# Last expert batch without a next gather, dummy matmuls in its waits, down weights in 8 KB runs, late constants from another queue

### What is the reference?

```python
def hier_moe(x, norm_g, w_grp, b_grp, w_exp, b_exp, w_gate, w_up, w_down):
    h = rms_norm(x, norm_g).reshape(-1, D_MODEL)
    ...
    comb = (one_hot(expert_id, N_EXPERTS) * wts[..., None]).sum(axis=1)   # tokens x 32

    def step(acc, params):
        wg, wu, wd, c = params            # (1024, 256), (1024, 256), (256, 1024)
        y = (jax.nn.silu(h @ wg) * (h @ wu)) @ wd
        return acc + c[:, None] * y, None
    acc, _ = lax.scan(step, jnp.zeros_like(h), (w_gate, w_up, w_down, comb.T))
    return x + acc.reshape(shp)
```

### Which lines change?

The last batch of each layer is written out behind the loops (on TensorE the last pair), with counts one lower for the loops. In it the next gather, the turning of its rows and what ScalarE and VectorE do for them are left out. Four dummy matmuls stand in the gather's place, and three ahead of the wait for the last batch's gate and up weights. The down weights are laid out with two neighbouring rows on a partition (one run of 8 KB) in place of two rows 128 apart (two runs of 4 KB); the turn of the hidden values takes every second column to fit. The 14 small loads of constants that later stages need move from ScalarE's queue, after the first norm, to SyncE's queue, behind the output projection's weights.

```diff
+WARM_FINAL, WARM_LANDING = 4, 3
...
                 else:
-                    w = moe_w_down.rearrange("l e (k p) n -> (l e) p k n", p=P)
+                    w = moe_w_down.rearrange("l e (p k) n -> (l e) p k n", k=KF)
...
             out_units(U_EV_OUT, ev_w_out)
+            late_loads()
             nb = moe_units(0)
...
-                def batch(p, odd, first=False):
+                def batch(p, odd, first=False, final=False):
...
                         pe.wait_ge(hid_ready[l], b)
+                    if final:
+                        keep_warm(WARM_LANDING, 3)
                     for k in range(KD):
...
-                    gather(b + 1)
+                    if final:
+                        keep_warm(WARM_FINAL, 3)
+                    else:
+                        gather(b + 1)
                     pe.wait_ge(hid_ready[l], b + 1)
                     pe.wait_ge(ct_ready[l], b + 1)
                     for k in range(KF):
-                        last = T.transpose(bank[1][:, k * P:(k + 1) * P], hid[:, k * P:(k + 1) * P], ident[:])
+                        last = T.transpose(bank[1][:, k * P:(k + 1) * P],
+                                           hid.rearrange("q (p k) -> q k p", k=KF)[:, k, :], ident[:])
                     last.then_inc(ht_full[l], 1)
-                    turn_gathered(b + 1)
+                    if not final:
+                        turn_gathered(b + 1)
...
-                with pe.Fori(1, n_pairs) as p:
+                with pe.Fori(1, final_pair) as p:
                     batch(p, 0)
                     batch(p, 1)
+                batch(final_pair, 0)
+                batch(final_pair, 1, final=True)
...
                 norm_drain(2 * layer)
-                if layer == 0:
-                    late_loads()
-                else:
+                if layer:
                     half(2, 7, halves_x, GATES)
...
-                    gathered_rows(b + 1)
+                    if not final:
+                        gathered_rows(b + 1)
...
-                    dve.wait_ge(ga_full[l], 2 * b + 2)
-                    onehots(b + 1, ch)
+                    if not final:
+                        dve.wait_ge(ga_full[l], 2 * b + 2)
+                        onehots(b + 1, ch)
...
-                    inputs(b + 1)
+                    if not final:
+                        inputs(b + 1)
```

More of the change, by code:

```diff
@@ L329, in program @@
         ove_i = sb("overflow_expert", [P, MAXOVER], I32)
-        nb_i = sb("batches", [P, 2], I32)
+        nb_i = sb("batches", [P, 4], I32)
         bank = [ctx.enter_context(nc.psum_tensor(f"bank{i}", [P, 512], F32)) for i in range(8)]
@@ L482, in head_gains, with late_loads @@
                                      allow_slow_non_contiguous=True).then_inc(gains2_landed, 16)
+            def late_loads():
+                loads = [(g_col[:, n, :], col(v)) for n, v in ((1, moe_norm[0]), (2, od_norm[0]), (3, moe_norm[1]))]
+                loads.append((w_gd[:], od_w_in[0, :, OD_UNITS * UC:].rearrange("(p k) n -> p k n", k=KD)))
+                for l in range(2):
+                    loads += [(w_rt[:, l, :, 0:NG], moe_w_grp[l].rearrange("(p k) n -> p k n", k=KD)),
+                              (w_rt[:, l, :, NG:], moe_w_exp[l].rearrange("(p k) n -> p k n", k=KD)),
+                              (b_rt[:, l, 0:NG], moe_b_grp[l:l + 1].broadcast_to([P, NG])),
+                              (b_rt[:, l, NG:], moe_b_exp[l:l + 1].broadcast_to([P, NE])),
+                              (pos_in[:, l, :].rearrange("l (h d) -> l h d", h=2),
+                               od_cmp_pos[0, l].rearrange("(h l) d -> l h d", h=2))]
+                assert len(loads) == N_LATE
+                for dst, src in loads:
+                    sp.dma_start(dst, src, allow_slow_non_contiguous=True).then_inc(late_landed, 16)
             def proj_units(u0, w, units, after_moe=None):
@@ L1056, in batch @@
                     for k in range(KF):
-                        last = T.transpose(bank[1][:, k * P:(k + 1) * P], hid[:, k * P:(k + 1) * P], ident[:])
+                        last = T.transpose(bank[1][:, k * P:(k + 1) * P],
+                                           hid.rearrange("q (p k) -> q k p", k=KF)[:, k, :], ident[:])
                     last.then_inc(ht_full[l], 1)
-                    turn_gathered(b + 1)
+                    if not final:
+                        turn_gathered(b + 1)
                     pe.wait_ge(ht_ready[l], b + 1)
                     for hf in (1, 0):
-                        if hf == 0:
+                        if hf == 0 and not final:
                             pe.wait_ge(xt_ready[l], 2 * b + 4)
@@ L1091, in moe @@
                 pe.wait_ge(list_ready, l + 1)
-                n_pairs = pe.value_load(nb_i[0:1, 1:2], min_val=OWN // 2, max_val=MAXB // 2)
-                with pe.Fori(1, n_pairs) as p:
+                final_pair = pe.value_load(nb_i[0:1, 3:4], min_val=OWN // 2 - 1, max_val=MAXB // 2 - 1)
+                with pe.Fori(1, final_pair) as p:
                     batch(p, 0)
                     batch(p, 1)
+                batch(final_pair, 0)
+                batch(final_pair, 1, final=True)
             mixer(0)
@@ L1108, in _ @@
             A.preload_act_table_set("natural_log_exp_and_others")
[L1110 to L1123, removed]
             def rms(n):
@@ L1291, in gathered_rows, with batch @@
                         A.copy(xg[:, hf * 512:(hf + 1) * 512], bank[2 + hf][:]).then_inc(xg_ready[l], 1)
-                def batch(b):
+                def batch(b, final=False):
                     act.wait_ge(gu_full[l], b + 1)
@@ L1306, in moe @@
                 act.wait_ge(list_ready, l + 1)
-                nb = act.value_load(nb_i[0:1, 0:1], min_val=OWN, max_val=MAXB)
-                with act.Fori(1, nb) as b:
+                final_b = act.value_load(nb_i[0:1, 2:3], min_val=OWN - 1, max_val=MAXB - 1)
+                with act.Fori(1, final_b) as b:
                     batch(b)
+                batch(final_b, final=True)
             mixer(0)
@@ L1618, in batch_list @@
                 chain(V.tensor_reduce(nb_s, nb_f, AX, ALU.add))
-                chain(V.tensor_scalar(nb_i[:, 1:2], nb_s, float(OWN // 2), None, ALU.add))
+                chain.count(V.tensor_scalar(nb_i[:, 1:2], nb_s, float(OWN // 2), None, ALU.add))
+                chain.count(V.tensor_scalar(nb_i[:, 3:4], nb_s, float(OWN // 2 - 1), None, ALU.add))
+                chain(V.tensor_scalar(nb_i[:, 2:3], nb_s, 2.0, float(OWN - 1), ALU.mult, ALU.add))
                 V.tensor_scalar(nb_i[:, 0:1], nb_s, 2.0, float(OWN), ALU.mult, ALU.add).then_inc(list_ready, 1)
@@ L1646, in inputs, with batch @@
                                         ALU.mult).then_inc(xt_ready[l], 1)
-                def batch(b, before):
+                def batch(b, before, final=False):
                     ch = Chain(dve, loop_dve[l], before)
-                    dve.wait_ge(ga_full[l], 2 * b + 2)
-                    onehots(b + 1, ch)
+                    if not final:
+                        dve.wait_ge(ga_full[l], 2 * b + 2)
+                        onehots(b + 1, ch)
                     dve.wait_ge(en_ready[l], b + 1)
@@ L1669, in moe @@
                 nb = dve.value_load(nb_i[0:1, 0:1], min_val=OWN, max_val=MAXB)
-                with dve.Fori(1, nb) as b:
+                final_b = dve.value_load(nb_i[0:1, 2:3], min_val=OWN - 1, max_val=MAXB - 1)
+                with dve.Fori(1, final_b) as b:
                     batch(b, b * per)
+                batch(final_b, final_b * per, final=True)
                 for t in range(NT):
```

### What does the profiler show before the change?

How to read it: one execution, slowest core, us unless ns; L and a number is a source line. 1 busy time by engine, 2 the same in 40 slices (tenths; PEclk the granted TensorE clock), 3 DMA queues, 4 the chain that set the end, 5 groups by cost and what they waited for, 6 DMA issues and landing times.

```text
span 851.3 us, 9855 instructions
## 1 busy us (share of the span) xinstructions
PE 716.2 (84%) x3577; PEld 373.2 (44%) x3577; DVE 253.4 (30%) x729; ACT 153.1 (18%) x410; POOL 117.0 (14%) x187
## 2 busy tenths in 40 slices
PE   6999899688787778779998997998687778779777
PEld 4877544452232122223687785554352223223222
DVE  1233443551221022022222226443561122022113
ACT  2122442110011011011212223332110011001001
POOL 8000011040111011010810000000211011011100
PEclk8999989799998898898999999799899998899899
DMA  9972235229999999999974222072049999999992
GB/s 260 322 281 100 99 153 192 100 82 412 398 420 415 416 421 417 416 418 312 349 210 149 99 99 100 1 296 73 27 178 369 416 421 417 415 419 419 415 417 108
DMA packets 71394, 234.77 MB, mean 276 GB/s; under 512 B 15552, under 2 KB 36032, under 8 KB 54976
## 3 DMA queue, kind: packets, MB, share of 16 engines
q1 hardware_dynamic: 65056, 233.86, 70.7%
q10 hardware_dynamic: 6304, 0.46, 0.8%
HBM read 233.25 MB, written 1.05 MB: 275 GB/s over the span
## 4 chain that ended last, share of the span: by engine, by line
PE 57%; DMA 29%; DVE 5%; SPq 4%; issue 3%; ACT 2%; POOL 0%; DVEq 0%; ACTq 0%
DMA ring<-in_moe_w_up_dram 29%; PE bank L1040 17%; PE bank L795 17%; PE bank L946 7%; SPq L516 4%; PE bank L1006 2%; PE bank L834 2%; PE bank L738 2%; PE bank L824 2%; PE bank L823 2%; PE bank L857 1%; PE bank L774 1%; PE bank L1081 1%; PE bank L1073 1%; PE bank L750 1%
## 5 line engine op out<-in xcount | busy, mean ns | idle before, releaser
L1040 PE MATMUL bank<-ring,arena 128*32 128x512 f32 x896 | 168.9, 718 | 68.3 <-DMA ring<-in_moe_w_up_dram 67.6
L795 PE MATMUL bank<-ring,h_transposed 128*128 128x256 f32 x640 | 143.8, 384 | 1.0 <-ACT h_transposed L1150 1.0
L795 PEld LDWEIGHTS bank<-ring,h_transposed 128*128 128x128 f32 x640 | 121.8, 192 | 19.5 <-issue 1.8
L1040 PEld LDWEIGHTS bank<-ring,arena 128*32 128x32 f32 x896 | 51.3, 129 | 176.2 <-issue 174.3
L1654 DVE TENSOR_SCALAR arena<-arena 128x256 f32<-128x256 f32 x16 | 4.7, 294 | 287.1 <-ACT arena L1295 287.1
L1040 PE MATMUL bank<-arena 128*32 128x512 f32 x128 | 74.5, 736 | 0.0
L1081 PE MATMUL bank<-arena 128*128 128x512 f32 x128 | 59.2, 605 | 11.3 <-ACT arena L1302 11.3
L1006 PE MATMUL bank<-x_normed,arena 128*128 128x512 f32 x144 | 66.6, 606 | 2.4 <-DVE arena L1636 2.4
L946 PE MATMUL bank<-ring,x_normed 128*128 128x512 f32 x128 | 62.4, 635 | 1.5 <-DVE x_normed L1418 0.8
L1295 ACT ACTIVATE arena<-bank 128x256 f32<-128x256 f32 x16 | 6.1, 383 | 291.8 <-PE bank L1040 291.8
L1073 PE MATMUL bank<-ring,arena 128*32 128x512 f32 x384 | 58.1, 595 | 0.0
(11 more groups left out here) (228 smaller groups left out, 774.7 us busy)
## 6 DMA issues: line engine op xcount, KB each, us to landing
ring<-in_moe_w_gate_dram SPq DMA_DIRECT2D x56, 1024.0 KB, 11.8
ring<-in_moe_w_up_dram SPq DMA_DIRECT2D x56, 1024.0 KB, 13.7
ring<-in_moe_w_down_dram SPq DMA_DIRECT2D x48, 1024.0 KB, 19.4
ring<-in_od_w_in_dram SPq DMA_DIRECT2D x11, 1024.0 KB, 11.9
ring<-in_ev_w_in_dram SPq DMA_DIRECT2D x9, 1024.0 KB, 11.6
arena<-in_moe_w_gate_dram SPq DMA_DIRECT2D x8, 1024.0 KB, 20.3
arena<-in_moe_w_up_dram SPq DMA_DIRECT2D x8, 1024.0 KB, 17.9
side_down<-in_moe_w_down_dram SPq DMA_DIRECT2D x8, 1024.0 KB, 19.9
```

What stands on the lines that cost most here:

```text
L795: last = T.matmul(bank[units[0] % 2][:, t * UC:(t + 1) * UC], hT[:, k, t * P:(t + 1) * P], w[:, k, :], start=(k == 0), stop=(k == KD - 1))
L1040: last = T.matmul(bank[0][g * TILE:(g + 1) * TILE, :], xt[:, k, g * TILE:(g + 1) * TILE], w, start=(k == 0), stop=(k == KD - 1))
```

### How long did it take before?

| | before |
|---|---|
| median of 3 runs | 853.44 us (847.54 to 853.45) |
| profiled execution, its own time | 853.1 us |
| span of the profiled execution | 851.3 us |
| TensorE matmuls busy | 716.2 us (84%) |
| VectorE, ScalarE, GpSimd busy | 253.4, 153.1, 117.0 us |
| mean granted TensorE clock | 0.926 |
| DMA moved | 234.77 MB in 71394 packets |
| of these packets under 8 KB | 54976 |

### What was expected?

The prediction took the two expert stages as bound by weight transfers, with DMA engines full. Transfers 2.7, tail 2.2 and clock 4.0 sum to 8.9 us off 853.4 us, so about 845 us, range 839 to 850 us.

### Faster or slower?

About level: a run takes 0.44% less time than it did.

| | before | changed |
|---|---|---|
| median of 20 runs | 853.45 us (847.54 to 860.72) | 848.97 us (842.52 to 856.9) |
| ratio, 95% interval | | 0.9956 (0.9935 to 0.9977) |
| profiled execution, its own time | 853.1 us | 845.79 us |
| its span | 851.3 us | 844.0 us |
| mean granted TensorE clock | 0.926 | 0.933 |

The ratio compares the means of the fast runs, without the slowest run of each kernel. By it the change saves 3.8 us (2.0 to 5.5 us), where 8.4 us were forecast. The medians differ by 4.5 us. The two profiled executions differ by more than that, 7.3 us, because single executions of either kernel scatter over more than 10 us.

The account below looks back on a forecast made before the run.

Parts of the forecast that it names:

- the clock term: Gate/up products behind each layer's last landing: three dummies shorten the idle stretch, probably keeping the clock up; 4 us counted.
- The price of that term: Last gate/up products: 9.98 us in layer 0, 8.56 in layer 1, against 6.9 at full clock; 4.8 us at most.
- The transfers: Expert stages: down weights in 8 KB runs pass about 1.9% faster, 1.3 us a layer, 2.7 us in both.
- The tail: Behind each layer's last gate/up products: copy and turns go, about 1.1 us less a layer, 2.2 us in both.
- The constants: Loads leave ScalarE early, where TensorE doesn't wait for it, and find SyncE's queue with time to spare: nothing gained.
- The strongest way to slower: Expert stages: 8 KB down weights pass 5% slower, dummies don't hold the clock: 858 us; chance of slower 0.05.

### Why was the prediction wrong?

The prediction said 845 us: 2.7 us from a faster passage of the down weights, 2.2 us from the shorter tail, 4.0 us from a clock kept high, and nothing from the constants. The kernel took 848.97 us, a ratio of 0.9956 (0.9935 to 0.9977), that is 3.8 us less than before. The first two terms alone, as the profiles measured them afterwards, give 2.3 + 2.2 = 4.5 us and so about 849 us. **By the profiles the main cause of the gain is these two, about equal in size, and the main cause of the miss is that the clock term gave nothing.**

- **The clock: the step that failed.** It was said that three dummy matmuls would shorten the idle stretch ahead of the last landing from 4 us to about 2.6 us and so probably keep the clock up. Neither came. In layer 0 the idle stretch was 3.96 us with three dummies and 3.94 us with none, and the granted clock fell to 0.50 both times; the gate/up products behind it took 8.72 us in both layers with three, 8.62 and 9.18 us with none. The three ran right after the previous batch, 8 us ahead of the landing. They used up time in which TensorE would otherwise have waited for the third expert's gate and up weights, which landed 5 us ahead of the fourth's in the run without dummies. What stands idle behind the third expert's products was left as it was. With the down weights back in runs of 4 KB, the same three dummies left 3.37 and 3.22 us idle, and the clock fell there too. With seven dummies, which pushed the third expert's products back until only 0.80 and 0.24 us stood idle before the landing, the clock stayed at full, the products took 7.03 us in both layers, and the kernel took 843.5 us, a ratio of 0.9878 (0.9843 to 0.9913). The mechanism was sound; the dose was too small, and the idle time that counted was what stood last before the landing. Whether the 2.6 us of the forecast would have kept the clock up isn't shown, as no run had an idle stretch between 0.80 and 3.22 us there.
- **The price of that term was also read too high.** It took 9.98 us for layer 0, from one execution. Over the batches of one trace these products take 8.73, 8.48, 8.78, 9.11, 9.41, 9.70 and 9.98 us behind like waits: the slow stretch wanders by batch, so 9.98 us was the top of a range and not the typical loss. Against the 8.72 us of the changed kernel, full clock gave back 1.7 us a layer, 3.4 us in both, where 4.0 were counted. The Trainium skill, on the page TensorE: Matmul & The Clock Gate, in Part 1 on the HAM clock gate, says that the activity monitor runs freely and that one kernel therefore shows a different number of slow matmuls from run to run. The trace agrees in kind, within one execution: 8.48 to 9.98 us at one place of the loop.
- **The transfers: the sum nearly right in the profile, by two errors that cancel.** It was said that each down unit passes about 1.9% faster, 1.3 us over the 28 units of a layer. That is 0.19 us for a batch. The period of a batch went from 30.12 to 29.83 us, that is 0.29 us: four periods took 120.5 us in all three kernels with 4 KB runs and 119.2 to 119.5 us in all five with 8 KB runs. But only these last four of the seven periods show it; over the first three, both layers together, the kernels with 8 KB runs were on average no faster. Over a whole layer 0.9 us in layer 0 and 1.5 us in layer 1 were left, 2.3 us in sum against 2.7 forecast.
- **In the times the transfers' term isn't settled.** The layout alone measured 1.0005 (0.9977 to 1.0033), which excludes a gain of 2.3 us in those runs, while the change with it and without it measured 0.9956 and 0.9997. In the profile of the layout alone the first expert layer ended 2.65 us earlier than before, and 2.4 us of this were lost again in the attention of layer 1, where the granted clock fell at about 524 in place of 531 us. The runs of the layout alone had a mean clock of 0.9225 against 0.928, which by an estimate from the runs themselves costs 3.6 us. Why the clock was lower stays open.
- **The tail: right.** It was said that the copy and turns behind the needless gather were worth 1.1 us a layer. From the end of the last gate/up products to the next stage it was 13.61 us and is 12.54 us in layer 0, and 17.95 and 16.86 us to the end in layer 1: 1.07 and 1.09 us. The new last batch alone measured 0.9977 (0.9948 to 1.0007), so in the time this term isn't clear of noise by itself.
- **The constants: no measurable effect, but not for the reason given.** It was said that TensorE doesn't wait for ScalarE there. With the constants back on ScalarE's queue and a high clock in the first 20 us, it waited 0.92 us ahead of the third unit of the first projection. In the trace of before a low clock had hidden this. The time, 0.9942 (0.9915 to 0.9970), shows no difference from the whole change.
- **The strongest way to slower** was to be uneven, slower passage of the 8 KB runs. The period was shorter in every profile with them.

The profiled executions, 853.1 and 845.79 us, seemed to confirm nearly the whole forecast. Of the 7.3 us between their spans, 1.4 us lie ahead of the first expert batch, where one had half clock for about 7 of the first 20 us and the other for about 3.5, and 1.1 us in the last products, where before had its worst batch. That is chance of the clock, and 20 runs of each kernel don't show it.

### What carries over to other kernels?

Dummy matmuls in a wait helped here only when they left next to nothing idle before its end: measure the idle time that is left right before the landing, and fill that. By the profiles, work removed from behind the last landing is worth its full length, while anything ahead of it is worth only what the transfers gain. When effects are near 0.3%, compare stretches that repeat within a trace (a period, a tail) for the mechanism, and twenty runs with their granted clocks for the time: a gain of 2 us can be lost again in a later stage whose clock falls earlier. Never take a clock's price from one place of one trace.

### What did the runs show of the hardware?

- The DMA engines showed a share of 1.0 with 4 KB runs and with 8 KB runs, and yet moved 410 to 415 and 419 to 423 GB/s while down units passed, about 2% more. The Trainium skill, DMA: Bandwidth & Descriptors, in the section Why small descriptors are slow (HBM only), gives a fixed overhead of about 3 cycles for each packet, beside a cycle for each 32 bytes. An estimate from it, 3 of 131 cycles at 4 KB and 3 of 259 at 8 KB, would be a gain of 1.1%. The rates show 2%, and the 0.29 us by which a period got shorter are 2.9% of the some 10 us in which its four down units pass; the measurement decides.
- The low clock behind a wait comes in a stretch that wanders against the kernel. In layer 1 of the kernel before, with a period of 30.12 us, the products behind the wait grew by 0.3 us from batch to batch (9.07, 9.38, 9.68, 9.98 us), then fell back to 8.56 us in the last batch; in layer 0 of the changed kernel, at a period of 29.83 us, they grow by about 0.45 us (8.74, 9.19, 9.63) and fall back to 8.38 us.
- Small loads behind each other on SyncE's queue held up the first expert unit's issue from 37.7 to 54.3 us. It cost nothing that the traces show: that unit is needed some 120 us later.
